# The causal mask of the diagonal blocks: from two matmuls on TensorE to one minimum on VectorE

## The chip, the cores and the metric

The kernel runs on the 8 cores of one Trainium2 chip. Each core computes one of the 8 batch elements, and no core reads another's data. The metric is the device time of the slowest core, in microseconds. 

## What is computed

One decoder layer for 2048 tokens of 1024 features, per core:

```
h   = RMSNorm(x) * (1 + scale1) + shift1;   q, k, v, fg, xin, bg, cg = split(h @ W_in)
A   = attention, 8 heads of 64: logits q.k/8 + F[t] - F[s],  F = cumsum(log sigmoid(fg + b))
      logits = where(k_pos <= q_pos, logits, -inf);  p = softmax(logits);  A = p @ v
B   = bg * causal_dwconv3(cg * xin)
x   = x + gate1 * (concat(A, B) @ W_out)
u   = causal_dwconv3(h2 @ W_up);   y = (silu(u_gate) * u_val) @ W_down;   x = x + gate2 * y
```

The change is in the line with `where`: how the entries with a key after the query are made to count nothing.

## The kernel before

The tokens go in four chunks of 512 (`tc` 0 to 3). A chunk has projections (units `v`, `fg`, `qk`, `cx`, `cc`, `cb`: eight matmuls of 512 columns each, L565, the first four under the name `h`), small units between them (`fin` is a sum of squares for the norms, L600; `mod` and `g1` are modulation, L608 and L616) and attention. The attention of chunk `tc` runs on TensorE interleaved with the projections of chunk `tc + 1`, that of the last chunk with the output projection (`oa`, `o`, also L565). In the profiled execution the chunks' attention takes about 106 to 190, 190 to 281, 281 to 381 and 381 to 485 us. Behind that come the two halves of the feed-forward part (L666, L683), without attention.

Attention is cut into `ITEMS`, 160 of them. Per chunk and head there are two of kind "m", on the diagonal, of 512 + 384 and 256 + 128 query columns for two blocks of 128 keys each, and `2 * tc` of kind "f", of 512 + 512 columns. So 64 items are of kind "m"; chunk 0 holds items 0 to 15, chunk 1 16 to 47, chunk 2 48 to 95, chunk 3 96 to 159. Keys lie on the partitions, queries on the columns. An item has three steps:

- `s`, scores on TensorE: a matmul per key block into two PSUM banks (L632). For kind "m" each is followed by a matmul of the identity and the tile `NEGM`, 0 or -1e30, that adds the mask to the first 128 columns of the block in PSUM (L636).
- `ex`, exponential on ScalarE: one instruction from PSUM to one of three SBUF tiles `PT`, in bf16 (L774).
- `p`, values on TensorE: a matmul per key block that adds to the head's bank `A` (L649). A column of ones in the values gives the denominator.

`s` of item i + 2 stands ahead of `p` of item i. After a head's last item ScalarE makes the reciprocal (`el`, L786 and L788), and VectorE multiplies with it (`em`, L1003).

VectorE does much else: copies of projections out of PSUM (`qc` L919, `vc` L881, `md` L977), the norm's multiplications (`qm` L931 and L936, `xn` L851), modulation of the transposed input (`ev`, L865, eight instructions), the convolution (`cz` L954 to L957, `ct` L965 to L971), and the residual (`ra`, `rb`, L1011). ScalarE has squares (`ns` L707 to L712, `sq` L739), norms' reciprocal roots (`rl` L750 and L752), the forget gates (`fe` L729, L731) and copies (`xs` L759, `bs` L766). GpSimd multiplies keys (`km` L1096), convolution (`cm` L1106) and, in chunk 2's stretch, folds a gate into the output weights (`fold` L1119).

In the first three chunks' attention the projections and small units rotate through two PSUM banks (6 and 7): each waits until the engine that reads the unit two places before in its bank has done so.

The order of every engine comes from one list, `SEQ`. `merge` interleaves the projections with the attention units by their estimated `cost`, and each unit's followers on the other engines get a due time after it (`put`); the list is sorted by time, and every engine takes its units in the order of the list, one after the other. An instruction that waits holds up all that stand behind it on its engine.

## Time and profile before

| | us |
|---|---|
| median of 3 runs (lowest, highest) | 968.37 (966.52, 969.49) |
| the profiled execution | 968.96 |
| its span on the slowest core, core 1 | 967.2 |
| spans of the 8 cores | 962.2 to 967.2 |
| busy in the span: TensorE | 866.4 (90%) |
| VectorE | 543.8 (56%) |
| ScalarE | 464.6 (48%) |
| GpSimd | 181.1 (19%) |

The span runs from the first to the last instruction of a core; the execution's own time is 1.8 us more. Busy shares are means over parts of the kernel with different limits, and the records of matmuls overlap, so that the distance between the starts of two matmuls tells what one costs, not the length of its record. Bracketed text behind a row of the timeline is the idle time of that engine just before the row, and what ended it. Rows of one line that follow each other are merged (x4). A row of the windows gives the busy time of TensorE's matmuls, of its weight loads, of VectorE, ScalarE and GpSimd, in that order. In the names, ps is PSUM and arena the one SBUF tensor from which all tiles are cut.

### The profile page before, as it was taken

Reading aid. Unit: us, or ns where it says so; the run is one execution under the profiler, and the core shown is the slowest. Engines: PE = TensorE matmul, PEld = TensorE weight load, DVE = VectorE, ACT = ScalarE, POOL = GpSimd, SP = SyncE. Lnnn points to the kernel's source line nnn. Section 1 sums busy time; section 2 is a strip of 40 time slices with the busy share of each in tenths; the row PEclk is TensorE's granted clock in tenths of the full one; section 3 lists DMA queues with packets and bytes.
Section 4 is the critical chain, followed back from the end, with each engine's and each line's share of the span. In section 5 each row is a group of like instructions: output and inputs, shape, how many; then the busy total and the mean of one; then the engine's idle time right before and its main releaser. Section 6 shows DMA issues by size and latency. Waiting matters only on the chain.

```text
span 967.2 us, 14697 instructions; the slowest of 8 cores (962.2 to 967.2 us)
## 1 busy us (share of the span) xinstructions
PE 866.4 (90%) x4448; PEld 401.0 (41%) x4448; DVE 543.8 (56%) x742; ACT 464.6 (48%) x686; POOL 181.1 (19%) x218
## 2 busy tenths in 40 slices
PE   1289869787989897999999999999999999999998
PEld 1234424343434343444444444444444444444443
DVE  4547645653474344324256788884356778778322
ACT  2334566576677776888723445454113434434000
POOL 3001032013102621000002332330001332331000
PEclk9989989999999999999999999999999999999999
DMA  8998375372301211955547877761686444331232
GB/s 163 185 201 171 55 125 92 47 137 43 52 23 55 67 45 43 209 161 148 159 121 188 161 131 118 122 114 36 189 217 148 70 69 85 66 65 23 91 126 88
DMA packets 54651, 106.63 MB, mean 110 GB/s; under 512 B 28592, under 2 KB 29872, under 8 KB 54192
## 3 DMA queue, kind: packets, MB, share of 16 engines
q0 software_dynamic: 13968, 47.73, 30.5%
q1 hardware_dynamic: 40608, 57.96, 21.1%
q8 instruction: 39, 0.64, 0.3%
q14 instruction: 36, 0.29, 0.1%
HBM read 129.29 MB, written 16.78 MB: 151 GB/s over the span
## 4 chain that ended last, share of the span: by engine, by line
PE 66%; DVE 11%; issue 9%; DMA 6%; ACT 6%; POOL 1%; DVEq 0%; ACTq 0%; POOLq 0%; SPq 0%
PE ps L666 23%; PE ps L565 16%; PE ps L683 16%; PE ps L632 5%; PE ps L649 4%; DMA arena<-w_v 4%; DVE arena L1021 3%; DMA arena<-x 2%; DVE arena L1024 2%; ACT arena L774 2%; DVE arena L919 1%; ACT arena L707 1%; DVE arena L931 1%; DVE arena L876 1%; ACT arena L750 1%
## 5 line engine op out<-in xcount | busy, mean ns | idle before, releaser
L666 PE MATMUL ps<-arena 128*128 128x512 bf16 x1408 | 307.3, 380 | 4.9 <-DVE arena L865 2.8
L565 PE MATMUL ps<-arena 128*128 128x512 bf16 x1056 | 273.6, 395 | 28.1 <-DVE arena L919 16.1
L666 PEld LDWEIGHTS ps<-arena 128*128 128x128 bf16 x1408 | 137.7, 98 | 172.9 <-issue 9.2
L565 PEld LDWEIGHTS ps<-arena 128*128 128x128 bf16 x1056 | 101.9, 101 | 154.1 <-issue 55.9
L774 ACT ACTIVATE arena<-ps 128x1024 bf16<-128x1024 f32 (+2 forms) x160 | 140.1, 895 | 51.0 <-PE ps L636 28.1
L683 PE MATMUL ps<-arena 128*128 128x512 bf16 x704 | 152.3, 379 | 0.9 <-DVE arena L1024 0.9
L1021 DVE SCALAR_TENSOR_TENSOR arena<-ps,arena 128x1023 f32<-128x1023 f32 x88 | 112.6, 1279 | 64.9 <-POOL arena L1134 32.5
L1024 DVE SCALAR_TENSOR_TENSOR arena<-ps,arena 128x1022 f32<-128x1022 f32 x88 | 112.8, 1282 | 9.2
L803 ACT ACTIVATE arena<-ps,arena 128x1024 f32<-128x1024 f32 x88 | 96.1, 1108 | 41.8 <-PE ps L666 41.6
L683 PEld LDWEIGHTS ps<-arena 128*128 128x128 bf16 x704 | 68.8, 98 | 84.1 <-issue 1.3
L632 PE MATMUL ps<-arena 128*128 128x512 bf16 (+1 forms) x320 | 90.5, 354 | 9.3 <-ACT arena L774 8.3
L649 PE MATMUL ps<-arena 128*128 128x512 bf16 (+1 forms) x320 | 85.4, 351 | 0.0
L807 ACT ACTIVATE arena<-arena 128x1024 f32<-128x1024 f32 x44 | 46.5, 1058 | 75.2 <-DVE arena L1024 74.6
L707 ACT ACTIVATE arena<-arena 128x1024 bf16<-128x1024 f32 x32 | 33.7, 1054 | 69.5 <-DMA arena<-x1d 35.0
L1062 POOL DMA_DIRECT2D arena<-w_up x44 | 25.0, 568 | 212.8 <-PE ps L666 190.8
L851 DVE TENSOR_SCALAR arena<-arena 128x1024 bf16<-128x1024 f32 x32 | 24.1, 752 | 66.9 <-ACT arena L712 49.9
L1159 POOL TENSOR_TENSOR arena<-arena 128x1024 bf16<-128x1024 f32 x20 | 47.0, 2351 | 77.5 <-DVE arena L1024 77.5
L802 ACT ACTIVATE arena<-ps 128x2 f32<-128x2 f32 x44 | 7.6, 173 | 96.1 <-PE ps L666 96.1
L1051 DVE TENSOR_TENSOR arena<-ps,arena 128x512 f32<-128x512 f32 x32 | 22.0, 688 | 53.7 <-PE ps L683 53.6
L632 PEld LDWEIGHTS ps<-arena 128*128 128x128 bf16 x320 | 30.3, 99 | 43.9 <-issue 19.5
L1011 DVE TENSOR_TENSOR arena<-ps,arena 128x512 f32<-128x512 f32 x32 | 21.5, 686 | 43.8 <-PE ps L565 40.1
L649 PEld LDWEIGHTS ps<-arena 128*128 128x128 bf16 x320 | 30.4, 99 | 33.5 <-issue 2.4
(89 smaller groups left out, 634.6 us busy)
## 6 DMA issues: line engine op xcount, KB each, us to landing
arena<-w_up POOLq DMA_DIRECT2D x44, 512.0 KB, 6.4
arena<-x SPq DMA_DIRECT2D x32, 512.0 KB, 5.3
arena<-w_ada POOLq DMA_DIRECT2D x24, 512.0 KB, 8.7
arena<-x1d SPq DMA_DIRECT2D x24, 512.0 KB, 5.4
x1d<-arena SPq DMA_DIRECT2D x16, 512.0 KB, 3.2
out<-arena SPq DMA_DIRECT2D x16, 512.0 KB, 3.2
arena<-w_down POOLq DMA_DIRECT2D x22, 256.0 KB, 8.0
arena<-w_out SPq DMA_DIRECT2D x8, 512.0 KB, 3.9
```

Of the source, the lines that this page charges most:

```text
L565: ins = pe.matmul(bank(BANK[u]), lhs, rhs, start=kc == 0, stop=kc == 7)
L632: ins = pe.matmul(P[:, off:off + n], KPAD[:, h, kb * 128:(kb + 1) * 128], QPAD[:, h, q0:512], start=True, stop=kind == "f")
L649: ins = pe.matmul(A[:, q0:512], VT[kb][:, h // 2, c0:c0 + 128], PT[i % 3][:, off:off + n], start=kb == 4 * tc, stop=i in GROUP_END and kb ...
L666: ins = pe.matmul(P[:, t2 * 512:(t2 + 1) * 512], UPAN[idx % 3][:, kc, gv * 128:(gv + 1) * 128], H2T[:, kc, hf * 1024 + t2 * 512:hf * 1024 ...
L683: ins = pe.matmul(bank(BANK["y", hf, g]), GT[j][:, t8 * 128:(t8 + 1) * 128], WDN[:, j, nh * 512:(nh + 1) * 512], start=j == 0, stop=j == N ...
L707: act.activation(out=SQJ, in_=tile_of(t), func=AF.Square, accum_out=SSQ[:, t:t + 1]).then_inc(s["a_ssq"], 1)
L774: act.activation(out=PT[i % 3][:, 0:width], in_=bank(BANK["s", i], 2)[:, 0:width], func=AF.Exp).then_inc(s["a_p"], 1)
L803: act.activation(out=AC[n % 4], in_=P, func=AF.Copy, scale=pk["fcw"][:, 3 * cc + 2:3 * cc + 3]).then_inc(s["a_sc"], 1)
L807: act.activation(out=AC[(2 * idx) % 4], in_=AC[(2 * idx) % 4], func=AF.Silu).then_inc(s["a_silu"], 1)
L1021: dve.scalar_tensor_tensor(out=ac[:, 1:1024], in0=P[:, 0:1023], scalar=pk["fcw"][:, 3 * cc + 1:3 * cc + 2], in1=ac[:, 1:1024], op0=ALU.mul ...
L1024: dve.scalar_tensor_tensor(out=ac[:, 2:1024], in0=P[:, 0:1022], scalar=pk["fcw"][:, 3 * cc:3 * cc + 1], in1=ac[:, 2:1024], op0=ALU.mult, o ...
L1159: pool.tensor_tensor(out=GT[j], in0=AC[(2 * idx) % 4], in1=AC[(2 * idx + 1) % 4], op=ALU.mult).then_inc(s["p_gt"], 1)
```

## The change

The matmuls of L636 are gone: `s` of an "m" item is two matmuls, as for the others. The exponential is taken of unmasked logits. A new unit `mk` on VectorE then takes, in place in `PT`, the minimum of the first 128 columns of both blocks and a tile `KEEP` that holds 3e38 where the entry counts and 0 where not: one instruction for both blocks (2 x 128 columns, the tile read twice), 64 in all. It waits for the item's exponential, and `p` of an "m" item waits for it besides. `mk` is due 1.4 us after its `s`. The planner's cost of `s` of an "m" item is 0.2 us lower, and with that `merge` sets many `s` and `p` half a projection earlier, and the units that follow them on other engines. The other lines of the kernel are the same, one to nine lines further down. The assignment of banks and what each unit waits for before it writes one are unchanged.

```diff
--- before.py
+++ after.py
@@ -31,7 +31,7 @@
     "a_rd", "a_sc", "a_car", "a_silu",
 
     "v_set", "v_oh", "v_gqk", "v_me", "v_a1", "v_xn", "v_ev", "v_v", "v_f", "v_qc", "v_k", "v_q", "v_z", "v_conv", "v_md", "v_a2",
-    "v_g", "v_norm", "v_res", "v_stt", "v_gt", "v_y",
+    "v_g", "v_mk", "v_norm", "v_res", "v_stt", "v_gt", "v_y",
 
     "p_wfg", "p_k", "p_cv", "p_fold", "p_edge0", "p_edge", "p_gt",
 ]
@@ -74,7 +74,7 @@
 def cost(u):
 
     if u[0] in ("s", "p"):
-        return sum(0.02 + n * 0.00042 for _, _, n, _ in ITEMS[u[1]][3]) + (0.2 if u[0] == "s" and ITEMS[u[1]][2] == "m" else 0.0)
+        return sum(0.02 + n * 0.00042 for _, _, n, _ in ITEMS[u[1]][3])
     return {"h": 0.86, "v": 0.86, "fg": 0.86, "qk": 0.86, "cx": 0.86, "cc": 0.86, "cb": 0.86, "oa": 0.86, "o": 0.86, "fin": 0.22,
             "nb": 0.6, "mod": 0.6, "g1": 0.5, "g2": 0.5, "me": 0.6, "u": 3.43, "ya": 4.3, "yb": 0.43, "y": 4.72}.get(u[0], 0.0)
 
@@ -248,6 +248,8 @@
             put(now + 0.1, ("gb", u[1] + (0 if u[0] == "g1" else 2)))
         elif u[0] == "s":
             put(now + 0.1, ("ex",) + key)
+            if ITEMS[u[1]][2] == "m":
+                put(now + 1.4, ("mk",) + key)
         elif u[0] == "p" and u[1] in GROUP_END:
             put(now + 0.2, ("el", GROUP_OF[u[1]]))
             put(now + 1.6, ("em", GROUP_OF[u[1]]))
@@ -506,7 +508,7 @@
         FCAR = small([128, 1]); ZCAR = small([128, 8])
         CAR = small([128, 44, 2]); EDGE = small([128, 44, 2]); ET = small([128, 44])
         pk = {k: PKT[:, a:b] for k, (a, b) in PK.items()}
-        IDENT, BONES, NEGM = KB[:, 0:128], KB[:, 128:256], KB[:, 256:384]
+        IDENT, BONES, KEEP = KB[:, 0:128], KB[:, 128:256], KB[:, 256:384]
         FCW3 = pk["fcw"].rearrange("p (n k) -> p n k", k=3)
         PANELS = [4, 5, 6, 7, 0, 1, 2, 3] + list(range(8, 24))
 
@@ -630,10 +632,7 @@
                     P = bank(BANK[u], 2)
                     for kb, q0, n, off in blocks:
                         ins = pe.matmul(P[:, off:off + n], KPAD[:, h, kb * 128:(kb + 1) * 128], QPAD[:, h, q0:512],
-                                        start=True, stop=kind == "f")
-                        if kind == "m":
-
-                            ins = pe.matmul(P[:, off:off + 128], IDENT, NEGM, start=False, stop=True)
+                                        start=True, stop=True)
                     ins.then_inc(s["pe_s"], 1)
                 elif u[0] == "p":
                     i = u[1]
@@ -643,6 +642,8 @@
                         pe.wait_ge(s["v_v"], 4 * (tc + 1))
                         freed(("A", g))
                     pe.wait_ge(s["a_p"], i + 1)
+                    if kind == "m":
+                        pe.wait_ge(s["v_mk"], N["mk", i])
                     A = bank(BANK["A", g])
                     c0 = 0 if h % 2 == 0 else 64
                     for kb, q0, n, off in blocks:
@@ -992,6 +993,14 @@
 
                         dve.wait_ge(s["pe_a"], len(ITEMS))
                     dve.tensor_copy(out=dst[:, k % 2 * 512:(k % 2 + 1) * 512], in_=bank(BANK[src])).then_inc(s["v_g"], 1)
+                elif u[0] == "mk":
+
+                    i = u[1]
+                    off = ITEMS[i][3][1][3]
+                    dve.wait_ge(s["a_p"], i + 1)
+                    diag = PT[i % 3][:, 0:2 * off].rearrange("p (a b) -> p a b", b=off)[:, :, 0:128]
+                    dve.tensor_tensor(out=diag, in0=diag, in1=KEEP.unsqueeze(1).to_broadcast([128, 2, 128]),
+                                      op=ALU.min).then_inc(s["v_mk"], 1)
                 elif u[0] == "em":
                     g = u[1]
                     tc, h = divmod(g, 8)
@@ -1284,8 +1293,8 @@
         oh[:, h] = np.where((p % 8 == h) & (part < 3), sign, 0.0)
     c1 = np.where((part == 1) | (part == 2), -1.0, 0.0).astype(np.float32).reshape(128, 1)
     c2 = np.where(part == 2, -1.0, 0.0).astype(np.float32).reshape(128, 1)
-    negm = np.where(p[None, :] >= p[:, None], 0.0, -1e30)
-    return np.concatenate([ident, bones, negm], axis=1).astype(_bf), oh, c1, c2
+    keep = np.where(p[None, :] >= p[:, None], 3e38, 0.0)
+    return np.concatenate([ident, bones, keep], axis=1).astype(_bf), oh, c1, c2
 
 
 def make_in_maps(x, c, w_ada, b_ada, norm1_g, w_in, b_forget, q_norm_g, k_norm_g,
```

Three places show what this does to the order of the engines; the rest differs in the same manner. In the rows of after, L1002 is `mk`.

VectorE at the end of chunk 0's attention, before: the convolution's last step, `qc` of the first query projection (L919), `ev` (L865 x8), `em` (L1003), `md`, the next `qc`.

```order
L971 SCALAR_TENSOR_TENSOR arena<-arena 128x512
L919 COPY arena<-ps 128x512
L865 TENSOR_SCALAR arena<-arena 128x512 x8
L1003 TENSOR_TENSOR arena<-ps,arena 64x512
L977 TENSOR_TENSOR arena<-ps,arena 128x2
L919 COPY arena<-ps 128x512
L1003 TENSOR_TENSOR arena<-ps,arena 64x512
```

After:

```order
L972 SCALAR_TENSOR_TENSOR arena<-arena 128x512
L1002 TENSOR_TENSOR arena<-arena 128x2x128
L1012 TENSOR_TENSOR arena<-ps,arena 64x512
L866 TENSOR_SCALAR arena<-arena 128x512 x8
L920 COPY arena<-ps 128x512
L978 TENSOR_TENSOR arena<-ps,arena 128x2
L920 COPY arena<-ps 128x512
L1012 TENSOR_TENSOR arena<-ps,arena 64x512
```

`em` and `ev` now stand ahead of the first `qc` (L920), and a minimum ahead of all three.

VectorE in chunk 2's attention, before: `cz` (L954 to L957), `ct` (L965 to L971) and `em` beside items 72 and 73.

```order
L954 TENSOR_TENSOR arena<-ps,arena 128x512
L955 COPY arena<-arena 128x2
L957 COPY arena<-arena 128x2
L965 TENSOR_SCALAR arena<-arena 128x512
L968 SCALAR_TENSOR_TENSOR arena<-arena 128x512
L971 SCALAR_TENSOR_TENSOR arena<-arena 128x512
L1003 TENSOR_TENSOR arena<-ps,arena 64x512
```

After:

```order
L955 TENSOR_TENSOR arena<-ps,arena 128x512
L956 COPY arena<-arena 128x2
L958 COPY arena<-arena 128x2
L1002 TENSOR_TENSOR arena<-arena 128x2x128
L966 TENSOR_SCALAR arena<-arena 128x512
L969 SCALAR_TENSOR_TENSOR arena<-arena 128x512
L972 SCALAR_TENSOR_TENSOR arena<-arena 128x512
L1002 TENSOR_TENSOR arena<-arena 128x2x128
L1012 TENSOR_TENSOR arena<-ps,arena 64x512
```

The minimum of item 72 stands between `cz` and `ct`, that of item 73 behind `ct`.

ScalarE in chunk 1's attention, near 224 to 230 us of the trace, before: `el`, `sq` (L739), an `ex` (L774), `rl` (L750, L752), the next `ex`.

```order
L786 ACTIVATE arena<-ps 64x512
L788 ACTIVATE arena<-arena 64x512
L739 ACTIVATE arena<-arena 128x512
L774 ACTIVATE arena<-ps 128x1024
L750 ACTIVATE arena<-ps,arena 128x512
L752 ACTIVATE arena<-arena 128x512
```

After:

```order
L787 ACTIVATE arena<-ps 64x512
L789 ACTIVATE arena<-arena 64x512
L775 ACTIVATE arena<-ps 128x1024
L751 ACTIVATE arena<-ps,arena 128x512
L753 ACTIVATE arena<-arena 128x512
L740 ACTIVATE arena<-arena 128x512
```

The exponential and `rl` now go ahead of `sq`.

## Rows read from the trace of the kernel before

**Rows 1.** windows: stretch, length, busy us (records) by engine, granted clock, DMA share, GB/s

```profile
106.00:384.00 278.00, 237.70 (x1387) 112.73 (x1388) 136.50 (x248) 184.78 (x281) 69.55 (x58) 0.95 0.35 67
384.00:485.00 101.00, 93.65 (x468) 42.73 (x466) 32.93 (x58) 80.48 (x112) 1.65 (x3) 1.00 0.64 169
```

**Rows 2.** chain that ended last, 106 to 485 us, share by line

```profile
by line: PE ps L565 37.3%; PE ps L632 12.9%; PE ps L649 11.2%; issue 10.7%; ACT arena L774 3.9%; DVE arena L919 2.8%; ACT arena L707 2.1%; ACT arena L750 1.4%; ACT arena L786 1.4%; POOL arena L1096 1.4%; PE ps L636 1.4%; DVE arena L893 1.2%
```

**Rows 3.** TensorE's timeline, last chunk: start, length, engine, line, operation

```profile
405.64 0.22 PE L636 MATMUL ps<-arena 128*128 128x128 bf16 x1
405.69 0.33 PE L632 MATMUL ps<-arena 128*128 128x384 bf16 x1
405.86 0.22 PE L636 MATMUL ps<-arena 128*128 128x128 bf16 x1
```

**Rows 4.** groups by line and shape: count, busy us, mean ns, idle before

```profile
L1055 DVE TENSOR_TENSOR arena<-arena 128x512 f32<-128x512 f32 x32 | 22.2, 693 | 13.6 <-DMA arena<-x1d 8.2 <-DVE arena L1051 5.4
...
L865 DVE TENSOR_SCALAR arena<-arena 128x512 bf16<-128x512 bf16 x48 | 16.1, 407 | 1.9 <-DMA arena<-arena 1.9
...
L977 DVE TENSOR_TENSOR arena<-ps,arena 128x2 f32<-128x2 f32 x16 | 2.5, 156 | 7.0 <-PE ps L608 6.8
```

**Rows 5.** timeline, end of the first chunk

```profile
175.78 0.63 ACT L788 ACTIVATE arena<-arena 64x512 f32<-64x512 f32 x1
175.88 0.69 DVE L919 COPY arena<-ps 128x512 f32<-128x512 f32 x1 [0.79 <-PE ps L565]
...
176.48 2.79 DVE L865 TENSOR_SCALAR arena<-arena 128x512 bf16<-128x512 bf16 x8
...
176.71 1.02 PE L565 MATMUL ps<-arena 128*128 128x512 bf16 x4 [0.25 <-DVE arena L919]
...
179.86 0.67 DVE L919 COPY arena<-ps 128x512 f32<-128x512 f32 x1
...
180.67 1.89 PE L565 MATMUL ps<-arena 128*128 128x512 bf16 x8 [0.22 <-DVE arena L919]
```

**Rows 6.** timeline, third chunk, items 72 to 76

```profile
332.29 2.35 POOL L1119 TENSOR_TENSOR arena<-arena 128x1024 bf16<-128x1024 f32 x1 [0.27 <-POOL arena L1096]
332.57 2.35 DVE L965 TENSOR_SCALAR arena<-arena 128x512 f32<-128x512 f32 x1 [0.53 <-DVE arena L957]
...
334.48 0.33 PE L649 MATMUL ps<-arena 128*128 128x256 bf16 x2
...
335.88 0.75 DVE L971 SCALAR_TENSOR_TENSOR arena<-arena 128x512 f32<-128x512 f32 x1
```

**Rows 7.** timeline, second chunk, item 20

```profile
199.33 0.92 ACT L774 ACTIVATE arena<-ps 128x896 bf16<-128x896 f32 x1
199.52 0.75 DVE L851 TENSOR_SCALAR arena<-arena 128x1024 bf16<-128x1024 f32 x1 [1.13 <-ACT arena L712]
...
200.19 0.69 DVE L881 CAST arena<-ps 128x512 bf16<-128x512 f32 x1
...
201.02 0.81 PE L565 MATMUL ps<-arena 128*128 128x512 bf16 x3
```

**Rows 8.** timeline of ScalarE, then of TensorE, last chunk, item 113

```profile
408.91 0.49 ACT L774 ACTIVATE arena<-ps 128x384 bf16<-128x384 f32 x1
...
410.02 0.33 PE L649 MATMUL ps<-arena 128*128 128x256 bf16 x2
```

**Rows 9.** timeline at three places where TensorE waits for ScalarE

```profile
119.36 0.59 ACT L786 ACTIVATE arena<-ps 64x512 f32<-64x512 f32 x1 [1.35 <-PE ps L649]
...
124.27 1.01 PE L565 MATMUL ps<-arena 128*128 128x512 bf16 x2 [3.33 <-ACT arena L729]
...
229.28 0.58 PE L565 MATMUL ps<-arena 128*128 128x512 bf16 x1 [1.40 <-ACT arena L750]
...
252.89 0.38 PE L632 MATMUL ps<-arena 128*128 128x512 bf16 x1 [0.91 <-ACT arena L774]
```

**Rows 10.** one line's instructions, L893: durations in ns, least, median, most

```profile
L893 DVE TENSOR_TENSOR_SCAN arena<-arena x3: 1283/1284/3137, 125.1 to 302.1; 128x512 f32<-128x512 f32 x3
```

## The prediction

> **What bounds the kernel now.** I read four views. First the windows: between 106 and 485 us, where scores and projections share TensorE, it is busy 331 of 379 us, VectorE about half of the stretch up to 384 us and GpSimd a quarter of it [rows 1]. After 485 us the kernel holds no attention item and nothing of the change acts there. So everything is decided in these 379 us. Second the chain of work that ended last, cut to this stretch: 61% of it is projection, score and value matmuls, 11% "issue", the rest copies on VectorE and steps on ScalarE; the mask matmuls of L636 are 1.4% [rows 2]. Third the timeline, for who waits in the first three chunks: projections rotate through two PSUM banks, and TensorE often starts a projection 0.14 us after the copy that frees its bank. There a late copy costs its full delay. Fourth the same timeline in the last chunk, where TensorE is near its own pace.
>
> **What leaves TensorE.** 64 masked items lose two matmuls each, 128 in all. A record says 0.22 us, but matmuls overlap: what counts is the distance of starts. L636 starts at 405.64 and the next matmul at 405.69; again 405.86 after 405.69, where 0.17 us belong to the 384 columns [rows 3]. One mask matmul holds TensorE 0.055 us, so 128 are worth 7.1 us if TensorE were the bound throughout. The chain puts 1.4% of 379 us on them, **5.3 us**. I take 5.3; the bounds are 0 and 7.1.
>
> **What VectorE gets.** 64 minima over 2 x 128 columns of bf16. No row shows such an operation. Two columns cost 0.156 us, 512 columns of float32 0.693, 512 of bf16 (another operation) 0.407 [rows 4]. Halfway between 2 and 512 columns that is 0.28 us at the bf16 rate and 0.425 at the float32 rate. I take 0.28, the row it is nearest to, since all operands are bf16 in SBUF; the bounds add up to 18 and 27 us, on an engine that is idle for half of the stretch. So the price isn't the work but what stands behind it: the minimum of item i waits for exp i, and VectorE takes its work in order. Everything after a minimum waits for that exp too, and the value matmuls now wait for everything ahead of the minimum. I went through the 64 places by setting VectorE's new order against the times of the trace.
>
> **Place A, end of the first chunk, +2.6 us.** In the trace VectorE copies the query projection (175.88), then runs the eight L865 (176.48 to 179.27); TensorE starts the next projection at 176.71, after waiting 0.25 us for that copy [rows 5]. In the new order the L1003 of this head, which needs the reciprocal of 175.78 to 176.41, and the eight L865 stand ahead of the copy. The copy moves from 175.88 to about 179.9, and that projection from 176.71 to 180.6. The next copy (179.86) waited for L865 before as well, so part of the delay was already there: it follows the projection now, at 182.7 instead of 179.86, and the two projections after it go 2.6 to 3.0 us later. Bounds 0 (a later wait hides it) and 3.9.
>
> **Place B, item 73, +2.7 us.** The three convolution steps end at 336.63, because the first of them took 2.35 us instead of 0.49 beside GpSimd's L1119, which started at 332.29 [rows 6]. The minimum of item 73 stands behind them in the new order, and its value matmuls start at 334.48 in the trace. They would start at 336.63, plus 0.28 for the minimum of item 72 that now stands ahead of the steps, 0.28 for its own and some 0.1 of semaphores, 337.2 or 337.3. If GpSimd's step falls elsewhere the convolution ends at 334.8 and 0.8 us remain. I take 2.7, bounds 0.5 and 2.8; the other minima behind a convolution have from 0.2 to 2.6 us to spare.
>
> **Place C, item 20, +1.2 us.** The exp ends at 200.25, but the minimum stands ahead of L851, which ran from 199.52; L851 moves to 200.6 and the copy behind it from 200.19 to 201.35. TensorE's next projection started 0.15 us after that copy [rows 7]. Bounds 0 and 1.3.
>
> **Smaller places, together +2.7 us.** Items 2 (a copy at 115.2 slips 0.35), 9 (0.35), 24 and 25 (0.6), 48 to 51 (0.8), the exps that go ahead of the convolution's copies in the first chunk (0.3) and the last chunk (0.3). In the last chunk the tightest item has an exp that ends at 409.40 and value matmuls at 410.02 [rows 8]: 0.62 us, which a minimum with two semaphores (0.28 + 0.12) just fits. Bounds 0.5 and 5.
>
> **The moved order, -3.8 us.** The planner's score units are 0.2 us cheaper, so many scores and value products stand half a projection earlier, and ScalarE's order follows. Three waits of TensorE shrink [rows 9]. At 124.27 it waits 3.33 us for L729, behind a reciprocal (119.36) whose value matmuls now come 0.9 us earlier: -0.9. At 229.28 it waits 1.40 us for L750, which stood behind L739 and an exp and now goes ahead of L739: -1.4. At 252.89 it waits 0.91 us for an exp that stood behind a square of L707 and now precedes it: -0.9. A fourth run of ScalarE (131.9 to 139.2) starts 0.6 us earlier. Bounds 0 and 3.8.
>
> **Clock, +0.5 us.** The granted clock is 0.95 up to 384 us [rows 1]; the stretches at half of full clock (1.2 of 2.4 GHz) begin where TensorE comes back from waits such as that of 3.33 us, and one of 3.4 us costs up to 1.7 us. Place A makes a wait of 3.9 us but shortens a later one. Half a microsecond, bounds 0 and 3.4.
>
> **Sum.** -5.3 - 3.8 + 2.6 + 2.7 + 1.2 + 2.7 + 0.5 = **+0.6 us**. The profiled execution took 968.96 us (span 967.2, the rest lies around it), the median of the runs is 968.37; 968.37 + 0.6 = 969.0 us.
>
> **Where a rule speaks against the change.** Two-input operations do wait for GpSimd: the scan of L893, usually 1.28 us, took 3.14 us [rows 10] in a stretch with GpSimd's 2.35 us step. The Trainium skill, SBUF — State Buffer, section Who interferes with whom, says that a VectorE instruction with two SBUF inputs and a GpSimd instruction that reads SBUF exclude each other for their whole length; by that rule each minimum can be held up, and the trace's scan agrees. The Trainium skill, VectorE: DVE Perf Modes, section The perf-mode tier table, gives two-tensor operations in bf16 two columns per cycle at best; by it the minimum would be about 0.29 us, an estimate, and the sum would stay.
>
> **Rivals.**
> 1. *The losses are hidden (faster).* The items have 2 to 9 us between exp and value matmuls in the first two chunks and the minima find an idle engine. For: VectorE idles half of the time [rows 1]. Against: TensorE's waits hang on single copies. Then only place A and half of the small ones stay: -9.1 + 2.6 + 1.4 = -5.1, 963.3 us.
> 2. *GpSimd holds up the minima (slower).* It is busy 69.6 of the 278 us up to 384 us [rows 1], some 60 of them with compute, so some 10 of 48 minima meet one of its steps (1.3 to 2.35 us) and wait 0.8 us on average, 8 us in all. If half of that lands ahead of a bank copy or value matmul it adds 4 us: 973 us. It decides from about 3 us on the path; above that the kernel is measurably slower. For: L965 and L893. Against: the steps are seldom where a minimum stands; the slack of items in the second and third chunk is 1.4 us and more.
> 3. *TensorE's work is the bound everywhere (faster, the whole 7.1 us).* Then 961 us at best. Against: the waits of 1 to 3 us in rows 5 and 9.
>
> **How the numbers follow.** Forecast (a tie of gains and losses, 965.5 to 971.3) 0.46; rival 1 0.21 and rival 3 0.05; rival 2, with the clock's upper bound in it, 0.28. Repeated runs tell 0.3% (2.9 us) from no change; so faster 0.26, within 0.3% 0.46, slower 0.28. The range runs from rival 1, less a little, to rival 2 with its bound: 962.5 to 974.5.
>
> **What the new profile would show.** A: the copy of the first query projection of chunk 1 directly behind eight tensor-scalars, and TensorE idle for over 3 us near 177 us. B: value matmuls of item 73 released by VectorE after 2 us or more. C: the projection near 201 us late by 1 us. Last chunk: 1.3 us shorter and hardly any wait for the minimum. Minimum: mean near 0.28 us; clearly over 0.35 means GpSimd or the slower rate. The wait groups would name the minimum as releaser of value matmuls for less than 8 us in total. I am wrong if the first three chunks shrink by 4 us or more (the losses don't exist), or if waits for the minimum spread over all chunks.

## The result and the profile after

The changed kernel takes 976.7 us on average where the kernel before takes 968.4 in the same runs: a ratio of 1.0086, with a 95% interval of 1.0067 to 1.0105. Some executions of either kernel are slow, with the cores of one die at a lower granted clock (one of the changed kernel's four took 1105.9 us), and all figures leave these out. The changed kernel is slower by 8.3 us; I had predicted 969.0, with a range up to 974.5. The prediction was wrong in its number and its range. The profiled execution took 976.9 us, its slowest core 975.2.

The windows of the kernel after, core 1, the columns as in [rows 1]:

```profile
106.00:384.00 278.00, 233.55 (x1269) 105.89 (x1268) 144.69 (x289) 180.99 (x275) 69.88 (x58) 0.92 0.32 64
384.00:485.00 101.00, 91.65 (x430) 40.14 (x429) 36.87 (x72) 79.42 (x112) 1.65 (x3) 0.98 0.68 167
```

TensorE is busy 4 us less up to 384 us, and the granted clock fell from 0.95 to 0.92. There are 118 matmul records fewer: 96 are the mask matmuls of 48 items, and of the others some now fall behind 384 us and some are missing from the trace. The attention now ends 8 us later (its last value matmul starts at 490.3 us instead of 482.5). From there on the two kernels run level, so all of the loss lies where the prediction looked for it.

The line of the minimum, core 1: durations in ns (least, median, most), then who waits:

```profile
L1002 DVE TENSOR_TENSOR arena<-arena x64: 270/292/2209, 109.2 to 479.7; 128x256 bf16<-128x256 bf16 x64
its engine sat idle before it (us, times) until:
  ACT arena L775: 33.2, 22
...
who waited for it (us, times):
  PE ps L650: 4.7, 3
```

The minimum takes 0.29 us, as taken (0.28); the Trainium skill's figure (VectorE: DVE Perf Modes, section The perf-mode tier table), from which I had estimated 0.29, agrees with this row. Only three value matmuls wait for one, 4.7 us together, all ahead of 384 us. VectorE stands still 33.2 us in front of minima, with its other work queued behind. Four of the 64 minima took over 0.5 us on this core, each beside a two-input step of GpSimd: 0.78 us at 133.51, 0.88 at 141.90, 2.21 at 320.02 and 0.51 at 323.24. None of the three value matmuls waited for one of these four.

The end of the first chunk, place A, which answers to [rows 5]. The timeline of core 1:

```profile
174.24 0.68 DVE L1012 TENSOR_TENSOR arena<-ps,arena 64x512 bf16<-64x512 f32 x1 [0.28 <-ACT arena L789]
...
174.85 2.66 DVE L866 TENSOR_SCALAR arena<-arena 128x512 bf16<-128x512 bf16 x8
...
177.43 0.68 DVE L920 COPY arena<-ps 128x512 f32<-128x512 f32 x1
...
178.26 1.87 PE L567 MATMUL ps<-arena 128*128 128x512 bf16 x4 [3.62 <-DVE arena L920]
```

The copy stands behind the eight tensor-scalars, as worked out from the order, and TensorE idles 3.62 us. What I had not priced stands in the last row: the four matmuls take 1.87 us instead of 1.02, and the next four, at 180.24, 1.91. In the windows of the kernel after and of the kernel before for the same 8 us, the granted clock is 0.57 against 1.00:

```profile
176.00:184.00 8.00, 5.16 (x15) 1.88 (x16) 3.56 (x9) 2.97 (x5) 0.00 (x0) 0.57 0.39 68
```
```profile
176.00:184.00 8.00, 5.15 (x37) 2.13 (x35) 6.88 (x16) 4.40 (x8) 1.45 (x3) 1.00 0.86 121
```

Items 60 and 73 in the fourth chunk's projections, the second of them place B. The timeline of core 1, first item 60, then item 73:

```profile
305.80 2.35 POOL L1128 TENSOR_TENSOR arena<-arena 128x1024 bf16<-128x1024 f32 x1 [4.05 <-DMA arena<-w_out]
...
306.29 2.94 DVE L894 TENSOR_TENSOR_SCAN arena<-arena 128x512 f32<-128x512 f32 x1 [4.76 <-ACT arena L732]
...
309.74 0.49 DVE L1002 TENSOR_TENSOR arena<-arena 128x256 bf16<-128x256 bf16 x2
...
310.17 0.54 PE L650 MATMUL ps<-arena 128*128 128x512 bf16 x2 [2.25 <-DVE arena L1002]
...
335.34 2.63 POOL L1128 TENSOR_TENSOR arena<-arena 128x1024 bf16<-128x1024 f32 x1 [0.27 <-POOL arena L1105]
...
335.87 2.66 DVE L969 SCALAR_TENSOR_TENSOR arena<-arena 128x512 f32<-128x512 f32 x1
...
339.30 0.28 DVE L1002 TENSOR_TENSOR arena<-arena 128x256 bf16<-128x256 bf16 x1
...
339.73 0.33 PE L650 MATMUL ps<-arena 128*128 128x256 bf16 x2 [1.98 <-DVE arena L1002]
```

Item 73 is place B as foreseen: the convolution ahead of the minimum is stretched beside GpSimd's fold (here it is the second step; in [rows 6] it was the first). Item 60 is its twin, and I had missed it: the same fold stretches the scan from 1.28 to 2.94 us, and this time a minimum stands behind the scan. The prediction had shown that scan itself, in [rows 10].

Place C, which answers to [rows 7], core 1. The row of TensorE shows 1.12 us of idle time, against the 1.0 foreseen:

```profile
200.89 0.29 DVE L1002 TENSOR_TENSOR arena<-arena 128x256 bf16<-128x256 bf16 x1 [1.97 <-ACT arena L775]
...
201.10 0.75 DVE L852 TENSOR_SCALAR arena<-arena 128x1024 bf16<-128x1024 f32 x1
...
201.76 0.68 DVE L882 CAST arena<-ps 128x512 bf16<-128x512 f32 x1
...
202.59 1.02 PE L567 MATMUL ps<-arena 128*128 128x512 bf16 x4 [1.12 <-DVE arena L882]
```

Of the waits in [rows 9] that of 3.33 us became 2.18, and that of 0.91 us is gone, as foreseen; that of 1.40 us is gone too, but one of 1.49 us, for the same line of ScalarE, stands at 218.70 now, two projections earlier. The surprise is the last chunk. I measure it from the start of the first addition of a residual (`ra` and `rb` on VectorE, 24 of them, one for each `oa` and `o`) to the start of the last. It took 97.1 us and should have become 1.3 us shorter. It takes 97.7 us on core 1 and 99.4 on core 3, and so on four cores each. The rows are of the kernel before, core 1, then of the kernel after, cores 1 and 3; their last two times are the starts of the first and the last:

```profile
L1011 DVE TENSOR_TENSOR arena<-ps,arena x24: 671/691/692, 385.1 to 482.2; 128x512 f32<-128x512 f32 x24
```
```profile
L1020 DVE TENSOR_TENSOR arena<-ps,arena x24: 671/690/692, 392.2 to 489.9; 128x512 f32<-128x512 f32 x24
L1020 DVE TENSOR_TENSOR arena<-ps,arena x24: 671/691/693, 388.5 to 487.9; 128x512 f32<-128x512 f32 x24
```

The 1.7 us between cores 1 and 3 are the clock's. On cores 0, 3, 4 and 6 the granted clock is at half for 3.4 us near 467 us, within the chunk, and those are the four cores with 99.4 us; on the other four it is not. The later runs with this order agree: exactly the cores with such a stretch between 461 and 469 us have 99.4. The next rows show where the order itself loses time. The first two are of the kernel before, the other three of the kernel after, TensorE's timeline of core 1 at item 132:

```profile
436.93 1.03 PE L565 MATMUL ps<-arena 128*128 128x512 bf16 x4
438.68 0.59 PE L632 MATMUL ps<-arena 128*128 128x512 bf16 x2 [0.72 <-ACT arena L774]
```
```profile
441.87 0.33 PE L650 MATMUL ps<-arena 128*128 128x256 bf16 x2
443.83 0.59 PE L634 MATMUL ps<-arena 128*128 128x512 bf16 x2 [1.63 <-ACT arena L775]
...
444.27 1.02 PE L567 MATMUL ps<-arena 128*128 128x512 bf16 x4
```

ScalarE has the same order at this place in both kernels: it does a square, two short steps and a reciprocal between two exponentials, and the scores of item 132 wait for the exponential behind them. Before, half an output projection stood ahead of these scores and filled most of the wait. Now it stands behind them, since the planner thinks masked scores cheaper, and TensorE idles. No minimum is concerned.

### The profile page after: what moved, and what is told of

It reads as the page before. It is cut to its first block, busy times and chain, and to the rows that moved or that the text cites. A ratio compares the mean times of both kernels' runs of the same rounds, so it can differ in the third digit from the quotient of the medians.

```text
span 975.2 us, 14633 instructions; the slowest of 8 cores (969.6 to 975.2 us)
## 1 busy us (share of the span) xinstructions
PE 865.6 (89%) x4320; PEld 393.7 (40%) x4320; DVE 560.2 (57%) x806; ACT 464.7 (48%) x686; POOL 181.5 (19%) x218
## 4 chain that ended last, share of the span: by engine, by line
PE 65%; DVE 12%; issue 9%; ACT 7%; DMA 5%; POOL 1%; DVEq 0%; ACTq 0%; POOLq 0%; SPq 0%
PE ps L667 23%; PE ps L567 16%; PE ps L684 16%; PE ps L634 5%; PE ps L650 4%; DMA arena<-w_v 4%; DVE arena L1030 3%; ACT arena L775 2%; DVE arena L1033 2%; ACT arena L708 1%; DMA arena<-x 1%; DVE arena L920 1%; DVE arena L866 1%; ACT arena L751 1%; DVE arena L932 1%
## 5 line engine op out<-in xcount | busy, mean ns | idle before, releaser
L634 PE MATMUL ps<-arena 128*128 128x512 bf16 (+1 forms) x320 | 87.2, 356 | 10.6 <-ACT arena L775 10.0
L650 PE MATMUL ps<-arena 128*128 128x512 bf16 (+1 forms) x320 | 86.5, 354 | 4.7 <-DVE arena L1002 4.7
L1060 DVE TENSOR_TENSOR arena<-ps,arena 128x512 f32<-128x512 f32 x32 | 22.0, 687 | 56.1 <-PE ps L684 56.0
L1002 DVE TENSOR_TENSOR arena<-arena 128x256 bf16<-128x256 bf16 x64 | 21.4, 339 | 34.1 <-ACT arena L775 33.2
```

The lines of the kernel that those rows point to most:

```text
L634: ins = pe.matmul(P[:, off:off + n], KPAD[:, h, kb * 128:(kb + 1) * 128], QPAD[:, h, q0:512], start=True, stop=True)
L650: ins = pe.matmul(A[:, q0:512], VT[kb][:, h // 2, c0:c0 + 128], PT[i % 3][:, off:off + n], start=kb == 4 * tc, stop=i in GROUP_END and kb ...
```

## Experiments

All were timed against the kernel before on the same chip, in 4 to 12 executions. I give ratios, and microseconds as ratio less one times 968.4. Intervals are 1.2 to 1.9 us to either side, 2.2 for the last run, so a difference of two rows is known to about 2 us only. What single places cost is therefore read from the traces as well.

### One: order, mask and minima apart

Four kernels: each of the two orders with the mask in its other place or nowhere.

Masks on VectorE in the old order, from the changed kernel:

```diff
-        return sum(0.02 + n * 0.00042 for _, _, n, _ in ITEMS[u[1]][3])
+        return sum(0.02 + n * 0.00042 for _, _, n, _ in ITEMS[u[1]][3]) + (0.2 if u[0] == "s" and ITEMS[u[1]][2] == "m" else 0.0)
```

Masks on TensorE in the new order is the kernel before with the same line changed the other way. No mask, in either order, is the kernel before, or that with the lower cost, with the following (keys after the query then count, so the result is not the layer's, and the scale of 0.5 keeps the exponentials small):

```diff
-                        if kind == "m":
-                            ins = pe.matmul(P[:, off:off + 128], IDENT, NEGM, start=False, stop=True)
-                    act.activation(out=PT[i % 3][:, 0:width], in_=bank(BANK["s", i], 2)[:, 0:width], func=AF.Exp).then_inc(s["a_p"], 1)
+                    act.activation(out=PT[i % 3][:, 0:width], in_=bank(BANK["s", i], 2)[:, 0:width], func=AF.Exp, scale=0.5).then_inc(s["a_p"], 1)
```

> The changed kernel with the planner's 0.2 us per masked score unit restored: masks on VectorE, order of the kernel before. Theory O (most of the +8 us is the new order of projections, exponentials and copies): 961 to 965 us, since the mask matmuls are gone and only the minima's waits remain. Theory M (the loss is made by the minima on VectorE, whatever the order): 972 to 978 us.

> The kernel before with the planner's cost lowered by 0.2 us alone: masks stay on TensorE, order of the changed kernel without minima. Theory O: 976 to 984 us (the order's cost plus the mask matmuls). Theory M: 965 to 969 us.

> The mask is left out altogether (128 matmuls of L636 gone, no minima; the exponential takes a scale of 0.5 so that values stay small); order of the kernel before. Shows what TensorE's share is worth by itself. My sum said 963.1 (5.3 us less); if TensorE's waits take up the room, 966 to 969. Theory O and M both say this one is the fastest of the four.

> The mask is left out (as in the run without masks in the old order, scale 0.5), with the order of the changed kernel. Theory O: 972 to 977 us, near the changed kernel, as the minima cost little. Theory M: 960 to 965 us, the minima being the whole loss.

| ratio to before (us) | order of before | order of after |
|---|---|---|
| mask on TensorE | 1 | 1.0025 (+2.4) |
| no mask | 0.9985 (-1.5) | 1.0006 (+0.6) |
| mask on VectorE | 1.0032 (+3.1) | 1.0086 (+8.3) |

Neither theory holds alone: set against the 968.4, three of the four runs lie between the ranges that the two had named, and the fourth, no mask in the old order, is the fastest, as both said. Read down the right column: the new order costs 2.4 us, leaving the mask matmuls out gives back 1.8, the minima cost 7.7. In the old order the matmuls give 1.5 and the minima cost 4.6. The loss of the order was not in my sum (which had it at -0.9 with place A), and TensorE's gain is a third of the 5.3 I took. As a difference of two rows it is known to some 2 us only, and the traces put it somewhat higher (table below); all readings lie under 5.3. Part of the reason: in the old order without masks, scores on core 3 wait 9.1 us for exponentials (14 times) instead of 8.1 (11 times), and projections 16.5 us for the copies instead of 15.9. The rows are the waits from 106 to 486 us, first of the run without masks, then of the kernel before (us in total, times, longest):

```profile
PE ps L565 <- DVE arena L916: 16.5, 15, 2.1
PE ps L632 <- ACT arena L771: 9.1, 14, 1.6
```
```profile
PE ps L565 <- DVE arena L919: 15.9, 15, 2.0
PE ps L632 <- ACT arena L774: 8.1, 11, 1.6
```

The granted clock goes the same way: its mean over cores and executions is 0.977 without masks in the old order and 0.980 before, 2.9 us of full speed. In the new order it fell from 0.984 to 0.980 when the masks went. Whether the lower clock is a cause or follows from the longer waits is not shown.

The traces of the four also place the order's cost. Taking the median over cores of when a unit ends, less the same for the kernel before, the new order with the mask on TensorE stands at -1.5 us ahead of place A, at +2.2 behind it, at -2.3 in the middle of the last chunk (`oa` 5) and at +0.8 at its end (`o` 11). So it costs 3.7 at A, wins 4.5 in between, and loses 3.1 in the second half of the last chunk. The wait at A is the order's and not a minimum's: with the new order and no minima it is 3.61 us on core 1. And so is the loss in the last chunk. The rows are of the new order with the masks on TensorE, where the stretch takes 99.0 us, and of the old order with minima, where it takes 95.9, both on core 1:

```profile
L1011 DVE TENSOR_TENSOR arena<-ps,arena x24: 672/692/693, 379.9 to 478.9; 128x512 f32<-128x512 f32 x24
```
```profile
L1020 DVE TENSOR_TENSOR arena<-ps,arena x24: 671/692/693, 387.3 to 483.2; 128x512 f32<-128x512 f32 x24
```

### Two: one place at a time, then all

The last chunk in the old order:

```diff
-        return sum(0.02 + n * 0.00042 for _, _, n, _ in ITEMS[u[1]][3])
+        return sum(0.02 + n * 0.00042 for _, _, n, _ in ITEMS[u[1]][3]) + (0.2 if u[0] == "s" and ITEMS[u[1]][2] == "m" and ITEMS[u[1]][0] == 3 else 0.0)
```

The others move units in the list `SEQ` behind its making: `ahead(x, u)` puts unit `u` directly ahead of `x`, `behind(x, u, v)` puts `u` and `v` directly behind `x`. First the two minima, then the copy at place A, then the two moves that the kernel with all repairs has besides (item 33's minimum ahead of the convolution, item 20's behind the next copy):

```diff
+ahead(("f1", 3), ("mk", 60))
+ahead(("ct", 3, 0), ("mk", 73))
+behind(("qc", 1, 0), ("em", 6), ("ev", 11))
+ahead(("ct", 2, 0), ("mk", 33))
+behind(("vc", 10), ("mk", 20))
```

> The changed kernel with the planner's 0.2 us restored for the 16 masked items of the last chunk alone, so that only that chunk goes back to the order of before. Theory L (the new order costs about 3 us in the last chunk, where squares stand ahead of exponentials that TensorE waits for): ratio to before 1.005, 3 us under the changed kernel. Rival (the order costs nothing there and the 3 us are the minima's): ratio stays at 1.008 to 1.009.

> The changed kernel with two of the 64 minima moved ahead on VectorE: item 60 ahead of the scan of the fourth chunk's forget gates, item 73 ahead of the three convolution steps. Theory P (two places where a VectorE instruction is stretched beside GpSimd's fold and the value matmuls wait 2.2 and 2.3 us for a minimum behind it make half of the loss): 4 to 5 us under the changed kernel, ratio 1.004. Rival (the minima cost by their number, everywhere): 0 to 1 us, ratio 1.008.

> The changed kernel with the copy of the first query projection of chunk 1 put back ahead of head 6's multiplication and the eight tensor-scalars. If place A costs what my prediction said: 2.6 us under the changed kernel, ratio 1.006; the traces of the four runs with and without masks say up to 3.7, ratio 1.005. If it is hidden anyway: ratio 1.008 to 1.009.

> The three repairs together (last chunk in the old order, minima of items 60 and 73 ahead, copy ahead at place A), and two more: item 33's minimum ahead of the convolution, item 20's behind the next copy. If the three add up, 10 to 11 us under the changed kernel: ratio 0.997, faster than before by 2 to 3 us. If each only moves the wait to the next place: ratio 1.001 to 1.005.

| changed kernel with | ratio | us to before | us to the changed kernel |
|---|---|---|---|
| last chunk in the old order | 1.0066 (1.0053 to 1.0079) | +6.4 | -1.9 |
| minima of items 60 and 73 ahead | 1.0061 (1.0048 to 1.0074) | +5.9 | -2.4 |
| copy ahead at place A | 1.0057 (1.0042 to 1.0071) | +5.5 | -2.8 |
| all repairs | 0.9960 (0.9946 to 0.9975) | -3.9 | -12.2 |

By these times the first two places cost less than their theories said (3, and 4 to 5 us), and place A what was foreseen (2.6 to 3.7). But three differences of 1.9 to 2.8 us, each known to some 2 us, don't by themselves tell a place from nothing. The traces do. For each core I take two stretches: the first three chunks, from the start of the first exponential to that of the first residual addition, and the last chunk as defined above. The table has the medians of the eight cores, in us. In the first stretch the cores of one run differ by 3 to 6 us; in the last chunk they agree within 0.2 us where one figure stands.

| trace of | first three chunks | last chunk |
|---|---|---|
| kernel before | 276.4 | 97.1 |
| no mask, old order | 276.0 | 96.0 |
| mask on VectorE, old order | 280.4 | 96.0 |
| mask on TensorE, new order | 276.3 | 99.0 |
| no mask, new order | 274.0 | 97.8 |
| changed kernel | 283.0 | 97.7 or 99.4 |
| last chunk in the old order | 283.0 | 95.9 |
| minima of items 60 and 73 ahead | 279.2 | 97.7 or 99.4 |
| copy ahead at place A | 279.6 | 97.7 |
| all repairs | 272.4 | 95.9 |
| masks on TensorE, repaired order (below) | 272.9 | 97.1 |
| no mask, repaired order (below) | 269.9 | 95.9 |
| minima twice (below) | 284.0 | 95.9 |
| fold as a memset (below) | 279.2 | 97.7 or 99.4 |

Each repair shortens its own stretch: the old order the last chunk by 1.8 or 3.5 us, the two minima the first three chunks by 3.8, the copy by 3.3. So the rivals fall: that the last chunk's loss is the minima's, that minima cost by their number alone, and that place A is hidden. In the last chunk, the scores' waits for exponentials over the whole chunk, on core 1, first after, then with the old order there:

```profile
PE ps L634 <- ACT arena L775: 8.6, 11, 1.6
```
```profile
PE ps L634 <- ACT arena L775: 5.8, 9, 1.6
```

With all repairs the kernel is faster than before by 3.9 us. The three repairs alone give 7.1 us as a sum, the five together 12.2, more than expected. Behind place A TensorE then has no wait of 3.6 us, and between 170 and 180 us no stretch at half clock begins on any core, where in the changed kernel one begins on all eight. The windows of the repaired kernel, core 5, at place A and at item 73:

```profile
172.00:180.00 8.00, 5.30 (x38) 2.21 (x35) 6.47 (x15) 3.80 (x7) 1.62 (x2) 1.00 0.41 68
330.00:334.00 4.00, 4.00 (x20) 1.76 (x18) 1.80 (x3) 2.04 (x3) 2.07 (x2) 1.00 0.47 131
```

In the kernel after, core 1, the granted clock was 0.57 at the first place and 0.57 from 340 to 344 us, behind item 73. Not every wait brings such a stretch: behind item 60, with a wait of 2.25 us, the granted clock is 1.00 from 310 to 314 us, and none of the eight cores has a stretch at half clock there. The mean over cores and timed executions is 0.983 with all repairs, and 0.977 for the changed kernel.

### Three: whose gain it is, and what stretches VectorE

Masks on TensorE in the repaired order is the kernel before with the cost line of the last chunk above and the move at place A. No mask in the repaired order is the same without the matmuls of L636, again with the scale of 0.5. The minima twice are the repaired kernel with this behind each minimum (value matmuls wait for the second, and the result is the same):

```diff
+                    dve.wait_ge(s["v_mk"], 2 * N["mk", i] - 1)
+                    dve.tensor_tensor(out=diag, in0=diag, in1=KEEP.unsqueeze(1).to_broadcast([128, 2, 128]),
+                                      op=ALU.min).then_inc(s["v_mk"], 1)
```

The fold without reading is the changed kernel with the following. The output weights are then constants, so the result is not the layer's, and the memset is shorter besides (0.95 us instead of 2.35):

```diff
-                    pool.tensor_tensor(out=WOUTG[kc], in0=STG, in1=G1B, op=ALU.mult).then_inc(s["p_fold"], 1)
+                    pool.memset(WOUTG[kc], 0.03).then_inc(s["p_fold"], 1)
```

> The kernel before (masks on TensorE) with the order of the run with all repairs: cost lower by 0.2 us in the first three chunks alone, copy ahead at place A. It asks what of the repaired kernel's gain is the mask's. Theory O2 (the gain is the order's: new order 1.1 us over before, less 3 us in the last chunk, less 4 us at place A): ratio to before 0.993 to 0.995, level with the repaired kernel or under it. Theory T (the gain is TensorE's freed time): ratio 0.998 to 1.000.

> The mask is left out (no matmuls of L636, no minima, exponential with scale 0.5) in the order with all repairs. What this lies under the run with masks on TensorE is what the mask matmuls cost: 2.5 us from the traces of the first four runs, 5.3 by my sum. What it lies under the repaired kernel is what 64 well placed minima cost: 1 to 2 us if they cost by their waits, 4 and more if by their number.

> The repaired kernel with each minimum taken twice, one after the other (same result, 64 more instructions, about 0.4 us each with the wait between them, 26 us more work on VectorE). Theory P (only minima behind a long step cost): 0 to 2 us over the repaired kernel, ratio 0.996 to 0.998. Theory N (VectorE's work is on the path): 4 us and more, ratio from 1.000.

> The changed kernel with GpSimd's fold (L1128) replaced by a memset of the same tile, which reads nothing; the output weights are then constants, so the result is not the layer's. Theory G (the scan and the convolution step that hold up the minima of items 60 and 73 are stretched from 1.3 and 0.7 us to 2.7 because GpSimd reads SBUF beside them): both go back to 1.3 and 0.75 us, the two waits of 2.2 us for a minimum shrink to under 1 us, ratio 1.004 to 1.006. Rival (the steps are long for another reason): waits and ratio as in the changed kernel, 1.0086.

| kernel | ratio (interval) | us |
|---|---|---|
| masks on TensorE, repaired order | 0.9966 (0.9953 to 0.9979) | -3.3 |
| no mask, repaired order | 0.9937 (0.9924 to 0.9951) | -6.1 |
| masks on VectorE, repaired order (from above) | 0.9960 (0.9946 to 0.9975) | -3.9 |
| the same, minima twice | 1.0064 (1.0049 to 1.0078) | +6.2 |
| changed kernel, fold as a memset | 1.0059 (1.0036 to 1.0082) | +5.7 |

The gain of the repaired kernel is the order's. With the masks left on TensorE the repaired order is 3.3 us faster than before, near to the 3.8 that my sum gave the moved order (3.5 with the 0.3 for the exponentials). The ratio of 0.9966 lies between the ranges of theories O2 and T, nearer to O2, and level with the repaired kernel as O2 said. Moving the mask then brings 0.6 us, less than the intervals can tell from nothing: the matmuls cost 2.8 us (2.5 expected from the traces, 5.3 by my sum), the minima, even well placed, 2.2 (1 to 2 expected).

The run with the minima twice missed the range of theory P by far: 10 us over the repaired kernel, with VectorE busy 18 us longer up to 492 us (core 3: 207.2 instead of 189.1). Theory N, as written, is the one it fits: VectorE's time is partly on the path. But the run doesn't tell the queue behind the minima from GpSimd's part. Eight of the second minima on core 3 took 1.1 to 2.4 us instead of 0.29, each beside a two-input step of GpSimd, and six value matmuls wait 4.9 us for a second minimum. This is the line of the second minimum of each pair, core 3:

```profile
L1026 DVE TENSOR_TENSOR arena<-arena x64: 292/293/2436, 109.7 to 478.5; 128x256 bf16<-128x256 bf16 x64
```

The one of 2.44 us stands at 335.15 us beside a fold that runs from 335.09 to 337.44, ahead of the convolution of item 73's place, and the value matmuls behind it wait 2.23 us.

The fold as a memset came out as theory G said. On core 1 the scan and the convolution's second step are back at their usual length, first without the reading fold, then in the kernel after:

```profile
L894 DVE TENSOR_TENSOR_SCAN arena<-arena x3: 1283/1284/1285, 124.8 to 304.4; 128x512 f32<-128x512 f32 x3
L969 DVE SCALAR_TENSOR_TENSOR arena<-arena x16: 751/752/755, 80.8 to 361.7; 128x512 f32<-128x512 f32 x16
```
```profile
L894 DVE TENSOR_TENSOR_SCAN arena<-arena x3: 1284/1285/2944, 125.8 to 306.3; 128x512 f32<-128x512 f32 x3
L969 DVE SCALAR_TENSOR_TENSOR arena<-arena x16: 752/752/2658, 81.0 to 368.1; 128x512 f32<-128x512 f32 x16
```

Value matmuls wait 2.0 us for minima in that run instead of 4.7, and the ratio is within what the theory said: 2.6 us of the loss by the ratio, 3.8 of the first three chunks by the traces, hang on the fold. The wait at item 73 did not vanish (0.86 us), as the convolution still stands ahead. These two lines alone don't say whether it is the reading or the length: the memset is over before either step begins. One minimum says it. It starts within a memset and takes 0.28 us, where the one at the same place in the kernel after starts within a fold and takes 2.21:

```profile
316.36 0.95 POOL L1128 MEMSET arena<- 128x1024 bf16 x1 [0.58 <-DMA arena<-w_out]
316.49 0.28 DVE L1002 TENSOR_TENSOR arena<-arena 128x256 bf16<-128x256 bf16 x1
```
```profile
319.73 2.35 POOL L1128 TENSOR_TENSOR arena<-arena 128x1024 bf16<-128x1024 f32 x1 [0.42 <-DMA arena<-w_out]
320.02 2.21 DVE L1002 TENSOR_TENSOR arena<-arena 128x256 bf16<-128x256 bf16 x1
```

This is as the Trainium skill has it (SBUF — State Buffer, section Who interferes with whom): an instruction with two SBUF inputs is held by a GpSimd instruction that reads, and not by one that only writes. The section also says that copies and tensor-scalars in their two-port modes shut GpSimd out, and are shut out by it, whatever it does. One place agrees: the first convolution step beside the memset takes 1.27 us instead of 0.49:

```profile
331.59 1.27 DVE L966 TENSOR_SCALAR arena<-arena 128x512 f32<-128x512 f32 x1
331.63 0.95 POOL L1128 MEMSET arena<- 128x1024 bf16 x1 [0.24 <-POOL arena L1105]
```

## Why the prediction was wrong, point by point

The miss is 7.7 us (8.3 measured, 0.6 predicted). The differences in the right column of the first table split it into three, each known to some 2 us.

- **What leaves TensorE: -5.3 predicted, -1.8 measured (-1.5 and -2.8 in the other orders).** This step failed. It priced the matmuls by their 1.4% of the chain [rows 2], as if whatever follows a mask matmul could start earlier. Where the next thing is a wait for an exponential or a copy, the wait can grow by what the matmul took. By the traces the price held in the last chunk, whose 16 items make 1.3 of the 5.3 us: leaving the matmuls out gives 1.1 or 1.2 in all three orders. It failed in the first three chunks, where 4.0 us were due and 0.4 came in the old order, 2.3 in the new and 3.0 in the repaired one. There the projections wait for their banks (15.9 us in all on core 3, rows above). I took the share of the chain as the likeliest value; here it was more than any of the three removals brought.
- **The moved order, with place A and the last chunk: about -0.9 predicted, +2.4 measured.** The gains came in size as worked out: the order without its two bad places brings 3.3 us (predicted 3.5). That is in part luck. I had set them at their upper bound, and of the three waits of [rows 9] one gave more than foreseen, one went as foreseen, and that of 1.40 us came back as one of 1.49. Place A costs 2.8 by its repair, 3.3 by the traces (predicted 2.6). The failed step is the last chunk, where I looked only at the minima (0.3 us, and they cost nothing there in the old order) and not at what stands ahead of the scores. The new order costs 1.9 us there, and 1.7 more on the four cores with a stretch at half clock. I had written that chunk off as near TensorE's own pace.
- **The minima: +6.3 predicted, and 0.5 for the clock; +7.7 measured.** The size was about right. Item 73 was found, with a wait of 1.98 us; item 60, 2.25 us, was missed though the stretched scan stood in [rows 10]. The two together are 2.4 us by their repair, 3.8 by the traces. Place C came as predicted. As the same minima cost 4.6 us in the old order and 2.2 in the repaired one, a sum over places of one order says little of another.
- **Clock: +0.5 with a bound of 3.4.** Mis-sized, and spread over the three points. The stretches at half clock behind A, item 73 and near 467 us are new; the mean granted clock went from 0.981 to 0.977 over cores, which on 970 us is 3.9 us of full speed. So the clock was nearer to the upper bound than to the value taken, as far as that lost speed lay on the path.

Of the rivals, the second has the right sign and a fair size, 973, and part of its mechanism: GpSimd does hold up VectorE in front of minima. But the fold's part is 2.6 us of the loss (3.8 by the traces), and it goes through the scan and the convolution. Its claim was that some ten minima themselves meet GpSimd's steps; four did on core 1, and no value matmul waited for one. What GpSimd's other reading steps cost is not shown, as they stayed in the run with the memset. Rivals 1 and 3 fell. (Against rival 3 I had named waits of 1 to 3 us in rows 5 and 9; rows 5 shows none above 0.79.) The signs I had named: A and C as stated; B as stated; waits for the minimum 4.7 us, under my 8; mean of the minimum above 0.28 only through those held up; the last chunk not 1.3 us shorter but longer. Neither of the two signs by which I had said I would be wrong came: the first three chunks did not shrink, and waits for the minimum stayed at three places.

What stays open: the five repairs bring 5 us more than the three single ones, a figure known to some 4 us; by the traces of the first three chunks the surplus is 3.5 (10.6 against 3.8 and 3.3). Two of the five were not run by themselves. That TensorE's stretches at half clock fall away with the waits is seen at the two places shown, but no run changes the clock alone.

## What to carry to other kernels

A small instruction moved from the bound engine to one that is half idle isn't free even at 0.29 us: ask what stands behind it and ahead of it in that engine's order, above all a two-input instruction beside GpSimd's reads. Look at the granted clock behind each new wait of TensorE: here it was at half behind 3.62 and 1.98 us, and at full behind 2.25. Take the share of the chain as the most that a removal may bring, and ask where a wait for another engine follows. And when an edit also shifts a planner's costs, time the shifted order by itself first: here it cost 2.4 us, and was worth 3.3 once two bad places were mended, with the mask left where it was.

## What the runs showed of the hardware that I had not expected

The same number of minima costs 2.2 us where each is well placed and 7.7 where they are not, and a second set on top of the first costs 10. In the last chunk of the kernel after, 3.4 us at a granted clock of one half near 467 us made the stretch 1.7 us longer (99.4 instead of 97.7). At place A, where TensorE waited 3.62 us up to 178.26, it was at 1.2 GHz instead of 2.4 from 176.4 to 183.2 us on core 1, and the projection behind the wait took 3.8 us for its eight matmuls instead of 1.9. A GpSimd memset of 0.95 us, which reads nothing, stood beside a one-input tensor-scalar in float32 that took 1.27 us instead of 0.49, while a two-input minimum that began within another memset kept its 0.28 us.
